# The order of work in the mixing stage of a decoder layer: first w_out product, two chunk splits and the pooling branch's rests

**Profile.** The page is one execution under the profiler, slowest core; times in us unless marked ns, Lnnn a source line. Parts: engine busy times, 40 slices in busy tenths (PEclk is TensorE's granted clock), DMA queues, the critical chain, the costliest instruction groups (busy, mean ns, idle before and its releaser), DMA issues.

```text
span 892.7 us, 13989 instructions
## 1 busy us (share of the span) xinstructions
PE 884.1 (99%) x4454; PEld 742.0 (83%) x4454; DVE 580.7 (65%) x999; ACT 534.5 (60%) x885; POOL 502.1 (56%) x385
## 2 busy tenths in 40 slices
PE   9999999999999999999999999999999999999998
PEld 7778888888888888887788888888888888888887
DVE  7698888888522623768967689888888722522552
ACT  5867777777534533668844677767776633443461
POOL 0476666666665464266657266666566475464440
PEclk9999999999999999999999999999999999999999
DMA  6534433343342244221324233334333353233311
GB/s 194 144 90 116 118 94 94 115 118 96 101 135 94 71 118 102 62 81 51 72 53 137 59 106 95 94 106 120 103 94 107 105 159 100 95 95 95 103 62 47
DMA packets 131049, 89.33 MB, mean 100 GB/s; under 512 B 11552, under 2 KB 116296, under 8 KB 131016
## 3 DMA queue, kind: packets, MB, share of 16 engines
q1 hardware_dynamic: 131000, 88.90, 33.6%
q10 hardware_dynamic: 16, 0.00, 0.0%
HBM read 86.80 MB, written 2.10 MB: 100 GB/s over the span
## 4 chain that ended last, share of the span: by engine, by line
PE 93%; DVE 3%; ACT 1%; issue 1%; POOL 1%; DMA 0%; SPq 0%; DVEq 0%; POOLq 0%; ACTq 0%
PE bank L1711 26%; PE bank L1656 17%; PE bank L1657 17%; PE bank L1658 17%; PE bank L1713 13%; PE bank L1671 1%; DVE xs L1094 1%; PE bank L1931 1%; DMA raw<-in_ffn_w_up 0%; POOL w_lo L413 0%; ACT act_f L590 0%; ACT bank L590 0%; DVE pr_lo L1467 0%; POOL w_lo L412 0%; DVE sumsq L1066 0%
## 5 line engine op out<-in xcount | busy, mean ns | idle before, releaser
L412 POOL TENSOR_TENSOR w_lo<-raw,w_hi 128x512 fp32r<-128x512 f32 x85 | 121.4, 1428 | 223.1 <-ACT w_hi L540 223.1
L1711 PE MATMUL bank<-h,w_hi 128*128 128x512 f32 x432 | 155.8, 399 | 0.0
L1185 DVE TENSOR_TENSOR wx_lo<-act_f,wx_hi 128x1024 fp32r<-128x1024 f32 x44 | 57.4, 1304 | 147.8 <-ACT wx_hi L661 147.8
L1656 PE MATMUL bank<-wx_hi,w_hi 128*128 128x512 f32 x352 | 137.1, 390 | 0.0
L1657 PE MATMUL bank<-wx_lo,w_hi 128*128 128x512 f32 x352 | 137.1, 389 | 0.0
L1658 PE MATMUL bank<-wx_hi,w_lo 128*128 128x512 f32 x352 | 137.1, 389 | 0.0
L1713 PE MATMUL bank<-h,w_lo 128*128 128x256 f32 x432 | 121.2, 281 | 0.0
L413 POOL TENSOR_TENSOR w_lo<-raw,w_hi 128x512 fp32r<-128x512 f32 x85 | 119.4, 1405 | 0.0
L661 ACT ACTIVATE wx_hi<-act_f 128x1024 fp32r<-128x1024 f32 (+1 forms) x44 | 46.6, 1060 | 117.3 <-PE bank L1658 117.3
L540 ACT ACTIVATE w_hi<-raw 128x1024 fp32r<-128x1024 f32 x85 | 88.3, 1051 | 36.6 <-PE bank L1658 36.4
L1656 PE MATMUL bank<-h,w_hi 128*128 128x512 f32 x268 | 105.8, 395 | 0.0
(11 more groups left out here) (245 smaller groups left out, 1989.7 us busy)
## 6 DMA issues: line engine op xcount, KB each, us to landing
raw<-in_ffn_w_down SPq DMA_DIRECT2D x44, 512.0 KB, 3.9
raw<-in_ffn_w_gate SPq DMA_DIRECT2D x42, 512.0 KB, 3.9
raw<-in_ffn_w_up SPq DMA_DIRECT2D x42, 512.0 KB, 3.9
raw<-in_w_ple_gate SPq DMA_DIRECT2D x8, 512.0 KB, 3.7
raw<-in_w_in SPq DMA_DIRECT2D x6, 512.0 KB, 4.0
raw<-in_w_in SPq DMA_DIRECT2D x8, 256.0 KB, 3.5
raw<-in_w_out SPq DMA_DIRECT2D x4, 512.0 KB, 3.4
raw<-in_w_out SPq DMA_DIRECT2D x8, 256.0 KB, 4.1
```

The lines of the kernel that those rows point to most:

```text
L412: pool.tensor_tensor(w_lo[:, slot, 0:WH], raw[:, slot, 0:WH], f32(w_hi[:, slot, 0:WH]), ALU.subtract)
L1185: nc.vector.tensor_tensor(wx_lo[:, par, :].rearrange("p (a c) -> p a c", a=2), act_f[:, bass.ds((g - half) * 2, 2), :], f32(wx_hi[:, par, ...
L1656: nc.tensor.matmul(dst, a_hi, b_hi, start=first, stop=False, skip_group_check=more)
L1711: nc.tensor.matmul(wide, w[0][:, k * P:(k + 1) * P], x[:, :, k, :], start=first and k == 0, stop=False, skip_group_check=not first)
```

**Timings so far.**

- time, median of 3 (lowest to highest): 893.16 us (892.8 to 893.66)
- the profiled execution: 894.48 us, span 892.7 us
- TensorE (PE) matmul busy: 884.1 us, 99% of the span
- VectorE (DVE), ScalarE (ACT), GpSimd (POOL) busy: 65%, 60%, 56%
- PE in the chain that ended last: 93%
- granted TensorE clock: 9 (90% or more) in every slice

**Task.**

```python
h = rms_norm(x, mix_norm[i])
z = h @ w_in[i]
u = z[..., :o_q]                                   # pooling branch, 512 channels
q = z[..., o_q:o_k].reshape(B, S, N_Q_HEADS, HEAD_DIM)
...
pool_y = causal_pool_mixer(u, pool_w[i], pool_scale[i])
q = rms_norm(q, q_norm[i])
k = rms_norm(k, k_norm[i])
attn_y = sliding_window_sink_attention(q, k, v, attn_sinks[i])
merged = jnp.concatenate([rms_norm(pool_y, pool_out_norm[i]),
                          rms_norm(attn_y, attn_out_norm[i])], axis=-1)
x = x + merged @ w_out[i]
```

**Patch.** Four orders change and no operation is added or taken away. On TensorE `wp(0)` goes ahead of `scores(3, 1)`, and `scores(3, 1)` goes behind `values(2, 0)`. On ScalarE `split(C_WP + 1)` and `split(C_WP + 2)` go later. On VectorE `pool_rest(2)` and `pool_rest(3)` go ahead of `row_max(3, 0)` and of the rests of block 2. On GpSimd the rest of chunk `C_WP` goes ahead of `win_sum(2)`, and `y_sum(1)` ahead of the rest of chunk `C_WP + 2`.

```diff
@@ GpSimd
             lo_of(0, C_POOLW + 1)
+            lo_of(1, C_WP + 1)
             win_sum(2)
             y_sum(0)
             win_sum(3)
             pool_sum(1)
             pool_sum(2)
             pool_sum(3)
-            lo_of(1, C_WP + 1)
             lo_of(2, C_WP + 2)
+            y_sum(1)
             lo_of(3, C_WP + 3)
-            y_sum(1)
             lo_of(0, C_WP + HALF)
@@ ScalarE
             y_square(0)
-            split(C_WP + 1)
             pr_round(1, 0)
             pr_round(1, 1)
...
             pool_round(3)
-            split(C_WP + 2)
             pr_round(2, 0)
             pr_round(2, 1)
             y_square(1)
             pool_sum_round()
+            split(C_WP + 1)
             y_round(1)
             pr_round(2, 2)
             pr_round(2, 3)
             pool_rsqrt()
             softmax(3, 0)
+            split(C_WP + 2)
             softmax(3, 1)
             norm_odd(3)
             split(C_WP + 3)
@@ VectorE
             norm_even(2)
+            pool_rest(2)
+            pool_rest(3)
+            pr_rest(2, 0)
+            y_gain(1)
+            pr_rest(2, 1)
             row_max(3, 0)
-            y_gain(1)
-            pr_rest(2, 0)
-            pr_rest(2, 1)
-            pool_rest(2)
             pool_sum_rest()
-            pool_rest(3)
             row_max(3, 1)
             wp_add(0)
@@ TensorE
             turn_probs(2, 0)
             turn_probs(2, 1)
-            scores(3, 1)
+            wp(0)
             turn_probs(2, 2)
             values(2, 0)
+            scores(3, 1)
             turn_probs(2, 3)
             pool_total()
-            wp(0)
             wp(1)
```

**Predicted.** The prediction took TensorE to bound the kernel: 1.01 us won, 0.3 and 1.4 us lost, about 0.2 us won upstream, so 0.5 us slower at 893.7 us, range 892.3 to 895.0 us.

**After the run.** Run time stayed within half a per cent, up by 0.15%.

| | before | after |
|---|---|---|
| time, median (lowest to highest), interleaved on the same chip | 892.85 us (891.52 to 894.48, 22 runs) | 894.17 us (893.23 to 895.28, 22 runs) |
| ratio to before, 95% interval | | 1.0015 (1.0009 to 1.0021) |
| profiled execution: span | 892.7 us | 893.2 us |
| PE matmul busy | 884.1 us | 883.5 us |

The change makes the kernel slower by about 1.3 us, 0.15%. Single executions scatter by more than that (891.52 to 894.48 us for the same kernel), so the spans of two profiled executions can't be subtracted; the length of one stretch of the mixing stage can.

A forecast was written before the change was run, and what follows sets the result against it.

The forecast's parts named there:

- the old wait of 1.0 us: TensorE ahead of turn_probs(2, 2): the 1.01 us wait for pr_rest(2, 0) goes, as that finishes while wp(0) runs.
- TensorE waits 0.3 us for the last rest of the pooling branch: Ahead of wp(0): pool_rest(3) ends near 433.1 us, the last square ending some 0.25 us earlier; about 0.3 us lost.
- about 0.2 us is won upstream: Upstream of the change: ScalarE work starts sooner without the split ahead of it, winning about 0.2 us.
- about 1.4 us lie open while the root is computed: Between pool_total and wp(1): wp(1) must wait until pool_rsqrt has read bank 6; about 1.4 us lost.
- the moved GpSimd work fits its gap: GpSimd ahead of win_sum(2): the rest of chunk C_WP, about 2.6 us, fits 3.18 us of idling and costs nothing.
- the later splits nor the later softmax: Later splits and later softmax of block 3: they keep two to three microseconds of slack before TensorE needs them.
- The sum: Whole kernel: 1.01 us won, 0.3 and 1.4 us lost, about 0.2 us won upstream; 0.5 us slower, 893.7 us.
- The range: Whole kernel's time: 892.3 to 895.0 us, with chance 0.87 for within 0.2%.

**Why the prediction was right, and which of its terms were off.**

**The cause.** The reordered kernel is slower by 1.3 us (ratio 1.0015, 1.0009 to 1.0021) because moving the first w_out product forward removed one TensorE wait and opened two. The wait of 1.01 us for the rest (the low part) of the attention probabilities is gone. In its place TensorE stands 0.55 us for the last rest of the pooling branch and 1.54 us for the reciprocal root of the pooled sum, whose bank the second product needs: the first product used to run in that time, and now nothing does. Listed waits went from 1.01 to 2.09 us, and the stretch of the stage that holds the change and the same work in both kernels, from block 2's transposes to the start of its last value product, from 16.90 to 18.25 us; the stage behind it took 55.35 us before and 55.33 us after. With four exponentials (1.97 us) put ahead of that root, the reordered kernel's wait grew from 1.54 to 3.50 us, while in the kernel before, where the first product still covers it, the same move brought a wait of 0.54 us. The ScalarE and GpSimd orders had no part in the loss: alone in the kernel before they measured 0.9997 (0.9988 to 1.0006), with that stretch at 16.56 us. The TensorE and VectorE orders were not tried one without the other.

**Point by point.**

- That the old wait of 1.0 us goes: right. The rest that ended it is now done under the first product.
- That TensorE waits 0.3 us for the last rest of the pooling branch: right in kind, 0.55 us measured. The step reckoned the last square on ScalarE 0.25 us sooner; it came at the same time (431.79 us against 431.74 us).
- That about 0.2 us is won upstream, since one split less stands ahead on ScalarE: wrong. With the split of 1.06 us gone ScalarE stood idle for 0.81 us until TensorE had turned the probabilities of block 1. That queue was not what set the pace; from the transposes of block 1 to those of block 2 it took 8.60 us before and after. With the ScalarE and GpSimd orders alone in the kernel before, 0.34 us was won behind that point, where TensorE still waited for VectorE's rests; in the reordered kernel TensorE waits for other things there, and the gain does not show.
- That about 1.4 us lie open while the root is computed: right, 1.54 us measured.
- That the moved GpSimd work fits its gap and costs nothing: right. It ended at 417.03 us, 0.69 us before the window sum that follows could start, and neither the later splits nor the later softmax brought a wait of TensorE.
- The sum: 0.5 us slower forecast, 1.3 us measured, in the range and within 0.2%, on the side that was forecast. On the stretch's 1.35 us the sum is 0.86 us short: 0.20 us for the gain upstream that did not come, 0.25 us for the pooling branch's rest, 0.14 us for the root, and 0.27 us that it left out, because a stop costs more than its listed idle time. The range, from 0.9 us faster to 1.8 us slower than the kernel before, would have held no change at all as well; that the steps were right is shown by the waits, not by the total.

**A stop costs more than the profile lists.** Idle time counts from the modelled end of the last matmul, 0.39 us behind its start, while a running engine starts the next one after 0.23 us; and the first matmul after a stop is followed after 0.30 us. So a stop between such matmuls costs some 0.2 to 0.3 us beyond its listed idle time: in the kernel before with the exponentials moved, a listed wait of 0.54 us lengthened the stretch by 0.85 us (16.90 to 17.75 us). Of the 1.35 us in the reordered kernel 1.08 us is listed idle time. The other 0.27 us lie at the stop of 1.54 us, counted from start to start: 0.17 us ahead of the second product, and 0.10 us in the 36 matmuls behind it (8.26 us against 8.16 us). The remaining differences of the stretch cancel. The Trainium skill, "TensorE: Matmul & The Clock Gate", section "Step-by-step: what each phase is for", says that the drain of one matmul overlaps the fill of the next, so that a stream is spaced by its columns alone. The 0.39 us of one matmul against the 0.23 us of spacing here agree.

**The clock.** In the reordered kernel the granted clock stayed at 1.00, the upper level, through the stop of 1.54 us, so no part of the 1.3 us is the clock's. The stretch around that stop (from and to us, length, then busy us and instructions of PE, PEld, DVE, ACT, POOL, and the granted clock, DMA share, GB/s):

```profile
440.00:442.00 2.00, 0.46 (x3) 0.23 (x2) 0.94 (x6) 1.97 (x5) 0.87 (x2) 1.00 0.31 88
```

With the stop lengthened to 3.50 us it fell within the stop to 0.50, the lower level, and stayed there for the first 5.6 us of the work behind it, in the profiled execution; that kernel took 1.0054 of the time before, not the 1.0037 that the wait alone would give. The Trainium skill, "TensorE: Matmul & The Clock Gate", section "What's actually happening", says that the array's clock is set, to full or half rate, by how busy the engine has been recently. These two runs agree.

**What would have been needed.** With the pooled sum taken ahead of the last scores the wait for the root fell to 0.64 us, and with the sum in a bank of its own it went away, yet both kernels measured 1.0007 (0.9998 to 1.0016), and their stretch took 17.88 and 17.87 us, 0.4 us less than in the reordered kernel and 1 us more than before: the products after it then waited for VectorE's adds. The wait of 0.29 us for the first add comes from the late row maximum ahead of it. Those of 0.42 and 0.53 us for the second add come with an add of 1.68 us in place of 0.69 us, while GpSimd was at work. By the times alone the two can't be told from the reordered kernel or from the one before; that the wait moved, and where to, the traces show.

**What to carry to other kernels.**

Before work is moved forward to fill a wait, look at what it covered where it stood: here a product of 2.8 us filled a wait of 1.0 us and laid open a wait of 1.5 us behind a sum. Relieving an engine of an operation brings the end nearer only if others waited for that engine; look for what it will wait for next. Count stops as well as idle time, and keep them short: 3.50 us here cost clock as well, 1.54 us did not. When a run's time can't settle a question of 1 us, the length of one stretch with the same work in it may.

**What the runs showed of the hardware that was not expected.**

The stop of 3.50 us cost more than itself: at the granted clock 0.50 the next twelve matmuls took 450.19 - 444.93 = 5.26 us, which take 2.82 us (437.69 to 440.51) at 1.00. They did so in the one execution that was profiled.

VectorE's add of two 128x512 operands that takes up each part of the w_out product (`x_t<-x_t,tmp`) took 0.69 us or up to 1.68 us. The seven traces hold it 56 times. In 22 of them a GpSimd instruction was running when it began, with more than 0.05 us left; these took 0.73 to 1.68 us, and each ended 0.54 to 0.56 us after that instruction, however much of it had been left. The other 34, with GpSimd idle, about to end or starting later, took 0.69 us. So in these traces an add that met a running GpSimd instruction was done only when that was over. With the pooled sum in a bank of its own, for example, GpSimd's instruction ended at 444.93 us, and the add, begun at 443.79 us, at 445.47 us. No run changed the GpSimd work alone to test it.
